# Winograd block products for column groups 1 to 6 of the input projection in a two-layer block kernel, one core

**Profiler page.** The page is one execution under the profiler, slowest core; times in us unless marked ns, Lnnn a source line. Parts: engine busy times, 40 slices in busy tenths (PEclk is TensorE's granted clock), DMA queues, the critical chain, the costliest instruction groups (busy, mean ns, idle before and its releaser), DMA issues.

```text
span 2802.3 us, 38646 instructions
## 1 busy us (share of the span) xinstructions
PE 2707.3 (97%) x13208; PEld 2150.3 (77%) x13208; DVE 1614.1 (58%) x2120; ACT 1189.8 (42%) x1779; POOL 1109.0 (40%) x753
## 2 busy tenths in 40 slices
PE   6999999999999998999999999999999999989998
PEld 4788888787777776878886777777788888868886
DVE  7744443304676776583015555554436766788888
ACT  4211123323555555442236667765434433334442
POOL 1222222121555554212221111211123988858886
PEclk9999999999999999999999999999999999999999
DMA  5333321344211213113330101101443343374442
GB/s 228 128 127 120 120 98 45 103 146 140 76 54 45 82 52 114 59 38 111 121 108 31 38 32 37 38 30 61 150 158 120 128 161 141 136 259 158 159 161 92
DMA packets 102110, 294.74 MB, mean 105 GB/s; under 512 B 9856, under 2 KB 10496, under 8 KB 101504
## 3 DMA queue, kind: packets, MB, share of 16 engines
q1 hardware_dynamic: 102016, 293.56, 29.7%
HBM read 220.12 MB, written 73.40 MB: 105 GB/s over the span
## 4 chain that ended last, share of the span: by engine, by line
PE 60%; issue 25%; POOL 6%; DVE 4%; ACT 3%; DMA 1%; POOLq 0%; SPq 0%; ACTq 0%; DVEq 0%
PE PS L847 27%; PE PS L1331 10%; PE PS L1383 5%; PE PS L1077 5%; POOL WL L2747 3%; PE PS L1049 2%; PE PS L982 2%; PE PS L1011 2%; PE PS L1026 2%; PE PS L1235 2%; POOL dL L2860 1%; PE PS L1216 1%; DVE dM L2679 1%; DVE bC L2296 1%; PE PS L1175 1%
## 5 line engine op out<-in xcount | busy, mean ns | idle before, releaser
L2747 POOL TENSOR_TENSOR WL<-WR,WH 128x1024 fp32r<-128x1024 f32 x147 | 367.7, 2501 | 1359.9 <-ACT WH L1421 1252.6
L847 PE MATMUL PS<-HH,WH 128*128 128x512 f32 x1712 | 546.0, 400 | 19.4 <-POOL WL L2747 5.9
L847 PE MATMUL PS<-HL,WH 128*128 128x512 f32 x1712 | 531.6, 392 | 0.0
L847 PE MATMUL PS<-HH,WL 128*128 128x512 f32 x1712 | 530.0, 391 | 0.0
L847 PEld LDWEIGHTS PS<-HH,WH 128*128 128x128 f32 x1712 | 315.4, 189 | 95.9 <-issue 26.3
L847 PEld LDWEIGHTS PS<-HL,WH 128*128 128x128 f32 x1712 | 323.4, 189 | 69.3
L847 PEld LDWEIGHTS PS<-HH,WL 128*128 128x128 f32 x1712 | 323.2, 189 | 69.3
L1421 ACT ACTIVATE WH<-WR 128x1024 fp32r<-128x1024 f32 x147 | 155.6, 1059 | 324.1 <-PE PS L847 226.6
L2771 POOL TENSOR_TENSOR bB<-bB,bC 128x256 f32<-128x256 f32 (+7 forms) x128 | 191.2, 1504 | 191.1 <-DVE bC L2296 191.1
L2296 DVE TENSOR_TENSOR_SCAN bC<-bN,EPSC 128x256 f32<-128x256 f32 (+7 forms) x128 | 222.7, 1751 | 57.3 <-ACT bN L1607 52.4
L2679 DVE TENSOR_TENSOR dM<-PS,dM 128x512 f32<-128x512 f32 x212 | 136.2, 678 | 1.6 <-PE PS L1383 1.2
(11 more groups left out here) (348 smaller groups left out, 5618.7 us busy)
## 6 DMA issues: line engine op xcount, KB each, us to landing
WR<-wst SPq DMA_DIRECT2D x149, 512.0 KB, 3.4
uRAW<-wst SPq DMA_DIRECT2D x32, 512.0 KB, 4.8
hid<-uT SPq DMA_DIRECT2D x32, 512.0 KB, 2.8
dRAW<-wst SPq DMA_DIRECT2D x64, 256.0 KB, 3.6
HLF<-hid SPq DMA_DIRECT2D x28, 512.0 KB, 8.9
GLF<-hid SPq DMA_DIRECT2D x28, 512.0 KB, 8.1
TMP<-mods SPq DMA_DIRECT2D x24, 512.0 KB, 4.2
MR<-mods SPq DMA_DIRECT2D x24, 512.0 KB, 5.3
```

The costliest lines, as they stand in the source:

```text
L847: last = pe.matmul(PS[:, dst0 + q:dst0 + q + HALF], l, rr[:, k * S + q:k * S + q + HALF], start=a, stop=z)
L2747: pool.tensor_tensor(WL[slot][:, :], WR0[:, :], WH[slot][:, :].bitcast(F32), ALU.subtract).then_inc(w_lo, 1)
```

**Timings so far.**

| | before |
|---|---|
| median of 3 runs | 2799.46 us (2798.52 to 2801.81) |
| span of the profiled execution | 2802.3 us |
| busy share: PE, DVE, ACT, POOL | 97%, 58%, 42%, 40% |
| input projection, from about 38 us to about 427 us | DVE busy 18 to 21 of each 40 us, POOL 9 to 11 of each 40 us |
| chunk 4, the first of column group 1, ended | 99.5 us |
| load of 512 KB of modulation rows, issue to landing, median | 5.3 us into MR, 4.2 us into TMP |
| DMA rate during the first 38 us, several loads queued | about 410 GB/s |

**Task.**

```python
def short_conv_layer(x, c, mod_w, mod_b, norm_g, w_in, conv_w, w_out):
    shift, scale, gate = modulation(c, mod_w, mod_b, 3)      # silu(c) @ mod_w + mod_b
    h = modulated_norm(x, norm_g, shift, scale)
    proj = h @ w_in                                          # 1024x1024 @ 1024x4096
    b_gate, c_gate, u, z = jnp.split(proj, 4, axis=-1)
    y = b_gate * causal_dwconv(c_gate * u, conv_w)
    y = y * jax.nn.silu(z)
    return x + gate[:, None, :] * (y @ w_out)
```

**Change tried.**

- Column groups 1 to 6 (24 chunks, 12 pairs) are computed by a Winograd form of Strassen's scheme. A pair of chunks is a 2x2 block matrix (output half by parity of k), the operand another (parity of k by half of the sequence); seven block products of 4 x 3 = 12 matmuls each take the place of 96 matmuls.
- GpSimd makes the four sums of weight blocks and all low parts; VectorE makes the 16 differences of operand blocks (`mix`) and their low parts (`mixed_lo`) once, behind the first group's loads and ahead of that group's convolution. ScalarE makes their high parts (`mixed_hi`), then the first weights.
- VectorE recombines the products by seven additions per pair of half-width tiles (`block_products`), and still does six modulation rows in each of the groups 1 to 6, now through one buffer instead of two. The first group has no modulation row and the last one has twelve.
- The normalised operand overwrites X, whose tiles then hold raw weights and block weights; x is loaded again during the last group. The y tiles 0 to 5 go to DRAM and come back during the last group, where they are split in high and low parts.
- The last group (7) runs as before, chunk by chunk, followed by `aout`.

```diff
@@ -157,6 +163,11 @@
 
 
 U_BANK = (2, 3, 4, 5, 6, 0, 1)
+A_BANK = (4, 5, 6, 0, 1, 2, 3)
+A_FREE = ((0, 1, 6, 2, 4, 5, 7), (0, 1, 7, 2, 4, 6, 8))
+A_MIX = {2: 0, 5: 1, 3: 2, 6: 3}
+A_MIX_KP = (1, 2, 0, 3)
+A_STORED = KT - 2
 U_FREE = (0, 1, 7, 2, 4, 6, 8)
 U_SUM = {2: 1, 3: 2, 4: 3, 5: 4}
 R_STORED = (0, 1, 3, 4, 2, 5, 6)
...
-            def load_mod(m, par):
-                sp.wait_ge(mod_done, m - 1)
+            def load_mod(m, par, before=1):
+                sp.wait_ge(mod_done, m - before)
                 sp.dma_start(MR[par], row(mods, m)).then_inc(ld_mod[par], 16)
 
-
...
+            def load_raw(p, par):
+
+                for m in range(2):
+                    sp.dma_start(A_RAW[par][m][:, :], row(wst, 2 * p + (C_ALAST + m))).then_inc(ld_x[par], 16)
+
+            def store_y(j):
+                sp.wait_ge(ain_y, j + 1)
+                sp.dma_start(row(y_b, j), T[3]).then_inc(st_y, 16)
+
+            for p in range(2):
+                sp.wait_ge(a_ready, KT + 4 * (p + 1))
+                load_raw(p, p)
+            with sp.Fori(A_FIRST, KT - 1) as j:
+                for m in range(MODS_J):
+                    if m in (1, 3):
+                        p = 2 * j + (m // 2 - 2 * A_FIRST)
+                        sp.wait_ge(sa_lo, 7 * p + 7)
+                        load_raw(p + 2, m // 2)
+                    if m == 1:
+                        store_y(j - 1)
+                    load_mod(MODS_J * j + (N_MODS_A + m - MODS_J), 0, before=0)
+            sp.wait_ge(sa_p, 7 * A_PAIRS)
+            sp.dma_start(WR0[:, :], wst[C_AOUT + A_SKIP]).then_inc(ld_w, 16)
+            last_mods = N_MODS_A + MODS_J * (KT - 2)
+            load_mod(last_mods, 0, before=0)
+            load_mod(last_mods + 1, 1)
+            sp.wait_ge(st_y, 16 * A_STORED)
+            for k in range(A_STORED):
+                sp.dma_start(kt(GLF, k), y_b[k]).then_inc(ld_x[2], 16)
+            load_mod(last_mods + 2, 0)
+            load_mod(last_mods + 3, 1)
+            sp.wait_ge(w_lo, C_AOUT)
+            for g in range(4):
+                sp.dma_start(X[:, 2 * g * S:2 * (g + 1) * S], xt[:, 2 * g * S:2 * (g + 1) * S]).then_inc(ld_x[3], 16)
+            for m in range(4, 2 * MODS_J):
+                load_mod(last_mods + m, m % 2)
+            load_w(C_AOUT + 1)
...
+            def block_pair(p, par, first=False):
+
+                for i in range(7):
+                    pe.wait_ge(sa_hi, 7 * p + (i + 1))
+                    pe.wait_ge(sa_lo, 7 * p + (i + 1))
+                    if first:
+                        if i == 2:
+                            pe.wait_ge(a_raw_lo, 3 * KT)
+                        if i == 3:
+                            pe.wait_ge(free[0], u[0] + 2 * A_FIRST)
+                        if i == 5:
+                            pe.wait_ge(free[1], u[1] + 2 * A_FIRST)
+                    elif i:
+                        pe.wait_ge(sa_e, 8 * p + (A_FREE[1 - par][i] - 8))
+                    else:
+                        pe.wait_ge(sa_c, p)
+                    for kp in range(4):
+                        w = slice(kp * P, (kp + 1) * P)
+                        for n, (l, low) in enumerate(((AH, False), (AH, True), (AL, False))):
+                            last = pe.matmul(a_bank(i), l[i][:, w], a_right(i, kp, low),
+                                             start=kp == 0 and n == 0, stop=kp == 3 and n == 2)
+                    last.then_inc(sa_p, 1)
+
             input_chunks(0, first=True)
-            with pe.Fori(1, KT) as j:
-                input_chunks(j)
-            chunks("aout", C_AOUT, KT, GH, GL, operand=(g_lo, 0))
+            block_pair(0, 0, first=True)
+            block_pair(1, 1)
+            with pe.Fori(1, A_BLOCKS) as i:
+                for m in range(2):
+                    block_pair(2 * i + m, m)
+            pe.wait_ge(sa_e, 8 * A_PAIRS - 4)
+            for n in range(4):
+                if n == 1:
+                    pe.wait_ge(sa_e, 8 * A_PAIRS)
+                chunk(C_ALAST + n, n % 2, n % 2, 2 * A_FIRST + (u[n % 2] + n // 2))
+            pe.wait_ge(g_lo, KT - 1)
+            pe.wait_ge(free[C_AOUT % 2], USED["aout"][C_AOUT % 2])
+            for k in range(KT):
+                if k == KT - 1:
+                    pe.wait_ge(g_lo, KT)
+                step(C_AOUT, C_AOUT % 2, C_AOUT % 2, GH, GL, k)
+            s1 = (C_AOUT + 1) % 2
+            chunk(C_AOUT + 1, s1, s1, USED["aout"][s1], GH, GL)
+            chunks("aout", C_AOUT, KT, GH, GL, first=1)
             u = USED["kv"]
             pe.wait_ge(free[0], u[0])
...
+            def mixed_hi(n):
+
+                kp = A_MIX_KP[n]
+                for i in A_MIX:
+                    if kp == 0 and A_MIX[i] == 2:
+                        act.wait_ge(w_lo, 4)
+                    if kp == 3 and A_MIX[i] == 0:
+                        act.wait_ge(ain_cu, 2)
+                    act.wait_ge(a_ready, KT + 4 * n + A_MIX[i] + 1)
+                    act.activation(a_mixed(GH, kp, i), a_mixed(GLF, kp, i), ACT.Identity).then_inc(a_raw_hi, 1)
+
+            def block_copy(p):
+                act.wait_ge(sa_p, 7 * p + 1)
+                if not (isinstance(p, int) and p == 0):
+                    act.wait_ge(sa_e, 8 * p - 6)
+                act.activation(AP1[:, :], a_bank(0), ACT.Identity).then_inc(sa_c, 1)
+
+            def block_weights(p, par, half, i, first=False):
+
+                if i in U_SUM:
+                    act.wait_ge(sa_s, 4 * p + U_SUM[i])
+                    act.activation(AH[i][:, :], ALF[i][:, :], ACT.Identity).then_inc(sa_hi, 1)
+                    return
+                act.wait_ge(ld_x[par], 32 * half + 48)
                 if not first:
-                    act.wait_ge(chunk_done, 4 * j + 2)
-                    act.activation(T[2], PAIR[0], ACT.Identity).then_inc(free[0], 1)
-                    split_w(4 * j + 2, 0)
-                    split_w(4 * j + 3, 1)
-                split_w(4 * j + 4, 0)
-
-                act.wait_ge(chunk_done, 4 * j + 5)
-                if first:
-                    act.wait_ge(f_lo, FILL["a"] + KT)
+                    act.wait_ge(sa_p, 7 * p + (i - 6))
+                elif i == 0:
+                    act.wait_ge(chunk_done, C_ALAST)
+                elif i == 6:
+                    act.wait_ge(a_ready, 3 * KT)
+                src = alternate(A_RAW[par][1 if i == 6 else 0], 1 if i else 0)
+                act.activation(by_blocks(AH[i]), src, ACT.Identity).then_inc(sa_hi, 1)
+
...
+            def block_sigmoid(p, j):
+                act.wait_ge(sa_e, 8 * p + 8)
+                act.activation(T[2], TP, ACT.Sigmoid).then_inc(ain_sg, 1)
+
+            def block_pairs(j, i, last=False):
+
+                p = 2 * i
+                block_copy(p)
+                for n in range(7):
+                    block_weights(p + 1, 1, i, n)
+                block_copy(p + 1)
+                if last:
+                    split_raw(0)
+                else:
+                    for n in range(7):
+                        block_weights(p + 2, 0, i + 1, n)
+                block_sigmoid(p + 1, j)
+
+            for n in range(4):
+                mixed_hi(n)
+            for n in range(2):
+                block_weights(0, 0, 0, n, first=True)
+            act.wait_ge(chunk_done, 5)
+            act.wait_ge(f_lo, FILL["a"] + KT)
+            act.activation(T[2], PAIR[1], ACT.Sigmoid).then_inc(ain_sg, 1)
+            for n in range(2, 7):
+                block_weights(0, 0, 0, n, first=True)
+            block_pairs(A_FIRST, 0)
+            with act.Fori(1, A_BLOCKS - 1) as i:
+                block_pairs(i + A_FIRST, i)
+            block_pairs(KT - 2, A_BLOCKS - 1, last=True)
+
+            act.wait_ge(ain_y, KT - 1)
+            act.wait_ge(sa_p, 7 * A_PAIRS)
+            act.activation(kt(GH, A_STORED), T[3], ACT.Identity).then_inc(g_hi, 1)
+            split_raw(1)
+            act.wait_ge(chunk_done, C_ALAST + 2)
+            act.activation(T[2], PAIR[0], ACT.Identity).then_inc(free[0], 1)
+            split_raw(2)
+            act.wait_ge(ld_x[2], 16 + 16 * A_STORED)
+            for k in range(A_STORED):
+                act.activation(kt(GH, k), kt(GLF, k), ACT.Identity).then_inc(g_hi, 1)
...
+            def mix(n):
+
+                kp = A_MIX_KP[n]
+                a, b = kt(X, 2 * kp), kt(X, 2 * kp + 1)
+                lower, upper = slice(0, HALF), slice(HALF, S)
+                done = KT + 4 * n
+
+                def shifted(dst, src, shift, other):
+                    return dve.scalar_tensor_tensor(out=dst, in0=src, scalar=shift, in1=other,
+                                                    op0=ALU.add, op1=ALU.subtract)
+
+                dst = {i: a_mixed(GLF, kp, i) for i in A_MIX}
+                dve.tensor_tensor(dst[2], a[:, upper], a[:, lower], ALU.subtract).then_inc(a_ready, 1)
+                shifted(dst[5], b[:, upper], col(COEF, 4 * KT + kp), a[:, upper]).then_inc(a_ready, 1)
+                dve.wait_ge(a_ready, done + 1)
```

(225 more changed lines are left out.)

95 lines of the change are left out of this document (43 added, 52 removed).

**After the run.** Run time went up by 1.1%.

The changed kernel took 2830.94 us (median of 4 runs, 2828.34 to 2833.09) against 2799.88 us: 31 us or 1.1% slower (ratio 1.0108, 95% interval 1.0094 to 1.0122). The profiled execution has a span of 2830.3 us.

A forecast was written before the change was run, and what follows sets the result against it. The prediction took TensorE to bound the input projection: 35 us gained, less 39 us of new waits and half rate at both ends, less 3 us of slips, made 7 us slower, 2806 us, between 2787 and 2822.

The forecast's parts named there:

- The gain: Input projection: twelve pairs at 19.2 instead of 21.8 us save 31 us, a first-group wait 4 more; 35 in all.
- The way in: Ahead of the block products: first product near 103 instead of 88.6 us, 14 us; convolution and evacuations later, 3 us.
- The output projection: Behind the last group: first output chunk starts some 8 us late; six further rows hold its last step another 8.
- The block groups: Six block groups: VectorE must fit additions, rows and full-width operations into 38.4 us; 3 us allowed for what slips.
- Half rate behind waits: Behind each long stall at both ends: matmuls at half rate, about 2 us, 6 us in all.
- The other side: ScalarE and VectorE interleave better at first transition, last y tile not waiting on rows: about 2786 us; faster given 0.28.

**Why the prediction was wrong, and why its direction was right.**

The main cause: TensorE does one eighth less work in the 24 chunks (32 us, plus 4 us of an old wait), but what the scheme and the moved modulation rows need falls mostly to VectorE and to one load queue, and TensorE lost 66 us in four places to waits for them (49 us) and to matmuls at half rate behind those waits (17 us). The largest part that a run took away is the loads of modulation rows inside the block groups: without them the kernel took 2813.3 us, 17.7 us less. The kernel went from 2799.9 to 2830.9 us. The forecast was slower by 7 us, 2806 us, with 2822 us as its upper bound: right in direction, because both ends of the changed stage were seen and sized about right, and wrong in size, because the stretch between them was not.

- **The gain** (31 us from seven products of 12 matmuls, read from the up projection's 19.2 us a pair, and 4 us of a wait that goes). Right: with the modulation rows cut short TensorE was busy 220 of 220 us through the block groups, at 0.2275 us a matmul, 19.1 us a pair.
- **The way in** (first product near 103 us, then 3 us for the banks). Right in size: 101.7 us, and a wait of 3.4 us at the fourth product. The forecast blamed ScalarE, which copies the last differences before it makes the first weights. With that order turned round the first product started 5.5 us sooner, the fourth only 1.6 us, and the kernel took 2828.9 us. By the trace what holds the start is VectorE's chain of 34 us, from the first difference at 82.9 to the evacuations at 117 us; no run shortened it.
- **The output projection** (8 us for the rows behind the reload of X and the six low parts, 8 us more for the last six rows). Right: waits of 6.4 and 9.2 us. With X loaded behind the rows and the next weights the kernel took 2823.1 us, 7.8 us less, of which 2.5 us are seen between the end of the last group and the first residual, against a kernel that differs from the changed one only in ScalarE's order on the way in; with six rows instead of twelve in the last group 2817.5 us, 13.5 us less, of which 10.4 are seen there. The rest lies ahead of these edits, where the traces differ by some 5 us.
- **The block groups** (3 us allowed for what slips). This step failed. TensorE waited 9.1 us for banks there, ran part of the time at half rate, and lost 12.8 us; and VectorE's lateness ran on into the last group, for which the forecast had no term: a bank wait of 4.3 us, one of 2.8 us for the next weights, half rate behind both, 13.4 us lost. The forecast counted VectorE's work (it is busy 180 of 220 us, so it fits) and named the single buffer, but gave the latency no term: six rows of a group go through one buffer, each load starts when the row before it is reduced, and VectorE stood idle for them 53 us over the whole projection, 35 of these between 130 and 345 us. With the loads of these groups left out and as many reductions of the same width kept the kernel took 2813.3 us, 17.7 us less, with no wait for VectorE's banks left in the groups and 0.5 us of waiting in the last group. With the reductions cut to 8 columns it took 2805.5 us, another 7.8 us less: the row work also slowed GpSimd's low parts from 1.44 to 1.84 us each.
- **Half rate behind waits** (6 us, for three waits). Too low: seven of the waits were followed by it. From the lost time less the waits, 3 us on the way in, 3.7 in the groups (12.8 - 9.1), 6.3 in the last group (13.4 - 4.25 - 2.83) and 4.3 at the output projection (19.8 - 6.36 - 9.17) make 17 us; by the distances of the matmuls' starts, the slow stretches behind the seven make 16. More waits than forecast, each with its tail, is the same error once more.
- **The other side** (half of the stalls vanish, 2786 us). It did not come; even the kernel with the 36 rows cut short took 2805.5 us, 1.0022 of the time before.

That VectorE and GpSimd slow each other was seen beforehand and is plain here: VectorE's products of two tiles in SBUF took 2.2 instead of 1.2 us while GpSimd worked, its additions of a PSUM bank and an SBUF tile 0.69 us in both cases. The Trainium skill, "SBUF — State Buffer", section "SBUF: two separate sides", says that the two engines share one port pair as an exclusive lock, which VectorE takes in a two-port performance mode, or for two inputs in SBUF against a GpSimd operation that reads SBUF. The trace agrees on who is slowed: the additions with one input in PSUM were not, the operations with two inputs in SBUF were, and so was the scaling of one tile (1.78 us at 108.8, 0.75 in the kernel before). That the lock is exclusive no row here shows.

The late rows behind the reload of X fit a queue that works in order: row 5 of the last group, issued 4 us behind the first of the four X loads, was reduced at 402.7 us after 8.0 us of waiting; with X issued behind the rows the wait for it was 2.6 us. The Trainium skill, "DMA: Bandwidth & Descriptors", section "Queues, rings and completion order", says that each DMA engine consumes the descriptors of a ring in order. The run with X behind the rows agrees: the rows came sooner, and the weights behind X landed at 430 us instead.

What stays open: the cost of the way in was read from the trace (19.9 us) and its order tested, but it was not taken away in a run. The loads of the rows were taken away, not given a second buffer, so what two buffers alone would give back was not measured. The edits in the block groups, of the reload of X and of the last rows were not put together in one kernel, so whether their 25.5, 7.8 and 13.5 us add up was not tried.

**What to carry to other kernels.**

- When a change takes work from TensorE alone and gives some to the others, lay out the time of one period of every helper engine with its waits, not its busy time: loads that go through one buffer cost latency plus work each, in series, and an engine that was busy 180 of 220 us stood idle for such loads in 35 of the other 40.
- A stage that ends late is paid again by the next: look for the order in which each engine takes its work at both ends of the changed stage, and keep what is needed soonest (the last operand, the bank release) ahead of work with no deadline, and large reloads behind small loads that someone waits for. Moving a large load by one place only moves the wait; ask what stands behind it next.

**What the runs showed of the hardware.**

- A wait ahead of the matmuls costs more than itself, but not always at once. Behind 4.9 us matmuls came every 0.43 us for 2.7 us. Behind 2.9 us (277.3) they first came every 0.23 us, fell to 0.43 us at 278.6 and were back at 0.23 us at 282.0. Behind 3.4 us at 116.4 they kept 0.23 us, and so they did behind 3.6 us (273.2) in the kernel with six rows in the last group, while behind 2.0 us (230.3) in the one with X behind rows and weights they fell to 0.43 us at 231.2. So the length of a wait alone does not tell its cost. The granted clock of the first case's stretch, 230 to 250 us, was 0.91 and TensorE's two rates answer to 2.4 and 1.2 GHz.
- GpSimd's subtraction of 128x512 took 1.44 us on average in one kernel and 1.84 us in another, with nothing changed but the width of 36 reductions on VectorE: the slowing goes both ways.
